# A two-block model layer on one core: softmax in pairs of units, head pairs in array halves, another order of the SSD masks and gates

## What was changed

Scores are reduced with a factor of -scale and a minimum, so the negated score goes straight to the exponential and the separate negation goes. Two units are handled in one step, with one reciprocal for both and four slots for the scores. Units are ordered so that two heads of a pair follow each other; their scores use the two row halves of the array (not in C, whose queries use all rows), and their value products alternate between the column halves. The first layer's weight subtractions during attention go from GpSimd to VectorE. In the SSD stage the lowering and raising of two heads is interleaved, two masks stand one convolution earlier, and the last four gate blocks and three subtractions go from the merge to the end of the SSD stage.

```diff
+        SOFT = 4
+        stat = sb("stat", [P, 3, SOFT])
@@ att_pe
-                if step < n:
-                    if step >= AHEAD:
-                        pe.wait_ge(att_biased, A.sets + step - AHEAD + 1)
-                    scores(pe, step, bank[step % AHEAD]).then_inc(att_scores, 1)
+                if step < n and step % A.together == 0:
+                    biased = step + A.together - AHEAD
+                    if biased > 0:
+                        pe.wait_ge(att_biased, A.sets + biased)
+                    for i in range(A.together):
+                        scores(pe, step + i, bank[(step + i) % AHEAD]).then_inc(att_scores, 1)
@@ att_dve
-                    link(dve.tensor_tensor_reduce(out=A.s[:, i % AHEAD, 0:w], in0=bank[i % AHEAD][:, 0:w], in1=A.bias(u), scale=1.0,
-                                                  scalar=-3e38, op0=ALU.add, op1=ALU.max, accum_out=st[:, 0:1]))
-                    dve.tensor_scalar(st[:, 1:2], st[:, 0:1], -A.scale, None, ALU.mult).then_inc(att_biased, 1)
+            def bias(i):
...
+                if i >= SOFT:
+                    dve.wait_ge(att_probs, A.first + (i - SOFT) // A.parts + 1)
+                dve.tensor_tensor_reduce(out=A.s(i)[:, 0:w], in0=bank[i % AHEAD][:, 0:w], in1=A.bias(u), scale=-A.scale, scalar=3e38,
+                                         op0=ALU.add, op1=ALU.min, accum_out=stat[:, LEAST, i % SOFT:i % SOFT + 1]).then_inc(att_biased, 1)
...
+            for step in range(0, n + AHEAD + 5, 2):
+                for i in (step, step + 1):
+                    if i in between:
+                        between[i](dve)
+                    if i < n:
+                        bias(i)
+                i = step - 2
                 if 0 <= i < n:
...
+                    dve.wait_ge(att_exp, A.sets + i + 2)
+                    link(dve.reciprocal(stat[:, SHARE, pair], stat[:, TOTAL, pair]))
...
+                    probs(i)
+                    probs(i + 1)
@@ att_act
-                    act.activation(s, s, ACT.Exp, bias=st[:, 1:2], scale=A.scale, accum_out=st[:, 2:3]).then_inc(att_exp, 1)
+                    act.activation(s, s, ACT.Exp, bias=stat[:, LEAST, j:j + 1], scale=-1.0, accum_out=stat[:, TOTAL, j:j + 1]).then_inc(att_exp, 1)
+        def unit(u):
+            return u // 4, u // 2 % 2, u % 2
@@ head_values
-                    last = pe.matmul(o[:, q0:L], v[:, k, HD * h:HD * h + HD], PT[:, h % 2, k, q0:L], start=k == 0, stop=k == n - 1)
+                    for s in range(2):
+                        h = 2 * blk + s
+                        last = pe.matmul(bank[4 + blk % 2][64 * s:64 * s + 64, q0:L], v[:, k, HD * h:HD * h + HD], PT[:, h % 3, k, q0:L],
+                                         start=k == 0, stop=k == n - 1)
@@ na_proj_dve, na_scores_of
-            if hf == 0:
-                link(dve.memset(qz, 0.0))
-                return pe.matmul(b[:, :], qz[:, h // 2, h % 2, qt * P:(qt + 1) * P], kT[:, h // 2, :], start=True, stop=True)
+                p = slice(64 * side, 64 * side + 64)
+                return pe.matmul(b[:, :], q_na[p, blk, qt * P:(qt + 1) * P], kT[p, blk, :], start=True, stop=True)
@@ programs of the engines
-                att_dve(dve, NA[hf], NA[hf].hooks[1])
+                att_dve(dve, NA[hf], NA[hf].hooks[1], between=na_splits_dve(hf))
-                for name in next_splits(hf):
-                    split_lower_pool(pool, name)
@@ ssd_act
-            def decay_heads(g, first, last):
-                for r in range(first, last):
-                    decay_head(GH * g + r)
+            def decay_pair(g, blk):
+                n = GH * g + 2 * blk
+                lower_decay(n)
+                lower_decay(n + 1)
+                raise_decay(n)
+                raise_decay(n + 1)
@@ ssd_dve
                 convolve(g, 3)
                 if g:
                     gate_heads(g - 1, 0)
+                    mask_heads(g - 1, 4, 6)
                 convolve(g, 4)
                 if g:
                     gate_heads(g - 1, 1)
-                    mask_heads(g - 1, 4, 6)
+                    mask_heads(g - 1, 6, 8)
                 convolve(g, 5)
                 if g:
                     gate_heads(g - 1, 2)
                     if g > 1:
                         normalise(g - 2)
-                    mask_heads(g - 1, 6, 8)
                     gate_heads(g - 1, 3)
...
             normalise(g)
+            dve.wait_ge(lo_made, SPLIT.index("na_0"))
+            for u in range(3):
+                split_lower(dve, f"na_{u}")
@@ ssd_pe, merge_pe
             squares_sum(pe, g, (2, 3))
+            for i in range(12, GATES):
+                gates(i)
...
-            feat_groups(pe, "gates", EARLY_GATES, hT, 0, L, GROUP["gates"] + EARLY_GATES, 16 - EARLY_GATES)
@@ merge_act
-            act.activation(gT[:, 0:EARLY_GATES, :], gT[:, 0:EARLY_GATES, :], ACT.Sigmoid)
+            act.activation(gT[:, :, :], gT[:, :, :], ACT.Sigmoid).then_inc(gates_opened, 1)
```

More of the change, by code:

```diff
@@ L942, in build @@
         AHEAD = 3
-        stat = sb("stat", [P, AHEAD, 4])
+        SOFT = 4
+        stat = sb("stat", [P, 3, SOFT])
+        LEAST, TOTAL, SHARE = range(3)
         counted = {"sets": 0, "units": 0, "values": 0}
@@ L959, in build @@
             before_bias = staticmethod(lambda dve, i: None)
+            together = 2
         def att_pe(pe, A, scores, value, between={}):
@@ L987, in att_dve @@
             n = A.units * A.parts
[L988 to L999, removed]
-                    link(dve.tensor_tensor_reduce(out=A.s[:, i % AHEAD, 0:w], in0=bank[i % AHEAD][:, 0:w], in1=A.bias(u), scale=1.0,
-                                                  scalar=-3e38, op0=ALU.add, op1=ALU.max, accum_out=st[:, 0:1]))
-                    dve.tensor_scalar(st[:, 1:2], st[:, 0:1], -A.scale, None, ALU.mult).then_inc(att_biased, 1)
-                i = step - 1
-                if 0 <= i < n:
[L1005 to L1022, removed]
@@ new lines, in bias @@
+            def bias(i):
+                A.before_bias(dve, i)
+                u, w = i // A.parts, A.width(i // A.parts)
+                dve.wait_ge(att_scores, A.sets + i + 1)
+                if i >= SOFT:
+                    dve.wait_ge(att_probs, A.first + (i - SOFT) // A.parts + 1)
+                dve.tensor_tensor_reduce(out=A.s(i)[:, 0:w], in0=bank[i % AHEAD][:, 0:w], in1=A.bias(u), scale=-A.scale, scalar=3e38,
+                                         op0=ALU.add, op1=ALU.min, accum_out=stat[:, LEAST, i % SOFT:i % SOFT + 1]).then_inc(att_biased, 1)
@@ new lines, in probs @@
+            def probs(i):
+                u, w = i // A.parts, A.width(i // A.parts)
+                e, pr, share = A.s(i)[:, 0:w], A.pr[:, u % AHEAD, 0:w], stat[:, SHARE, i % SOFT:i % SOFT + 1]
+                if i % A.parts == A.parts - 1 and u >= AHEAD:
+                    dve.wait_ge(att_turned, A.first + u - AHEAD + 1)
+                if A.parts == 1:
+                    dve.tensor_scalar(pr, e, share, None, ALU.mult).then_inc(att_probs, 1)
+                elif i % 2 == 0:
+                    link(dve.tensor_scalar(lam_of[1][:, 0:w], e, share, None, ALU.mult))
+                else:
+                    dve.scalar_tensor_tensor(pr, e, share, lam_of[1][:, 0:w], ALU.mult, ALU.add).then_inc(att_probs, 1)
@@ new lines, in att_dve @@
+            for step in range(0, n + AHEAD + 5, 2):
[5 more added lines that the diff above has]
+                i = step - 2
+                if 0 <= i < n:
+                    pair = slice(i % SOFT, i % SOFT + 2)
+                    dve.wait_ge(att_exp, A.sets + i + 2)
+                    link(dve.reciprocal(stat[:, SHARE, pair], stat[:, TOTAL, pair]))
+                    if A.parts == 2:
+                        second = stat[:, SHARE, i % SOFT + 1:i % SOFT + 2]
+                        link(dve.tensor_tensor(second, second, lam_of[0], ALU.mult))
+                    probs(i)
+                    probs(i + 1)
+                for i in (step - AHEAD - 4, step - AHEAD - 3):
+                    if 0 <= i < n and i % A.parts == A.parts - 1:
+                        after(dve, i // A.parts)
@@ L1042, in att_act, with head_of @@
                     act.copy(A.turned(u), A.turned_bank(u)[:, 0:k * P].rearrange("p (k q) -> p k q", q=P)).then_inc(att_copied, 1)
+        def unit(u):
+            return u // 4, u // 2 % 2, u % 2
+        def head_of(u):
+            blk, qt, side = unit(u)
+            return 2 * blk + side
         def head_values(A, v, PT, heads, causal, first, store):
             def value(pe, u):
-                h, qt = u // 2, u % 2
-                if qt == 0:
+                blk, qt, side = unit(u)
+                if qt == 0 or side == 0:
                     return
-                blk, side = h // 2, h % 2
                 pe.wait_ge(att_copied, A.first + u + 1)
-                if side == 0 and blk >= 2:
+                if blk >= 2:
                     pe.wait_ge(att_stored, first // 2 + blk - 1)
-                n = A.width(1) // P
```

(111 more changed lines are left out.)

21 lines of the change are left out of this document (6 added, 15 removed).

## What the kernel has to compute

```python
# every attention, per head and block of 128 queries
s = einsum('qd,kd->qk', q, k) * scale + bias_or_mask
p = softmax(s, axis=-1)
o = p @ v
# A only: the difference of two maps
a = softmax(s0) - lam * softmax(s1)

# SSD, per group of 8 heads and direction
seg = a_cs[..., :, None] - a_cs[..., None, :]
Lm = exp(where(lower, seg, -inf))
y = einsum('ls,rls,srp->lrp', C @ B.T, Lm, x) + carried_state_part
u = y * silu(z); u = u * rsqrt(mean(u * u) + eps)      # over a group
mix = (sigmoid(g_na) * (o_na @ w_na) + sigmoid(g_ssd) * (y_ssd @ w_ssd)) @ w_out
```

## The kernel as it stood

| what | value |
|---|---|
| median of 3 runs | 2547.0 us (2546.7 to 2548.48) |
| profiled execution, its own time | 2545.38 us |
| its span | 2543.6 us |
| mean granted TensorE clock | 0.884 |
| TensorE busy over the span | 2012.9 us (79%) |
| VectorE, ScalarE, GpSimd busy | 872.5, 707.4, 265.3 us |
| first layer's attention, two halves | about 127 to 166 and 232 to 277 us |
| SSD stage | about 277 to 627 us |
| merge | about 628 to 740 us |
| experts | about 770 to 1700 us |
| attentions A and B | about 1818 to 1868 us |
| attention C | about 2232 to 2268 us |
| share of the chain that ended last | PE 53%, DMA 32%, DVE 8%, ACT 4%, issue 2% |

### Profiler output for the unedited kernel

The page is one execution under the profiler, slowest core; times in us unless marked ns, Lnnn a source line. Parts: engine busy times, 40 slices in busy tenths (PEclk is TensorE's granted clock), DMA queues, the critical chain, the costliest instruction groups (busy, mean ns, idle before and its releaser), DMA issues.

```text
span 2543.6 us, 27613 instructions
## 1 busy us (share of the span) xinstructions
PE 2012.9 (79%) x11128; PEld 1264.0 (50%) x11128; DVE 872.5 (34%) x1659; ACT 707.4 (28%) x1229; POOL 265.3 (10%) x240
## 2 busy tenths in 40 slices
PE   5999998888977566665666666667879999998998
PEld 3766876667962111111111111116749974657984
DVE  3353476775661000000000000005646542555642
ACT  3243355566431000000000000004434431353531
POOL 2020144435011000000000000001010000120000
PEclk8999899999988887778777787878889998998998
DMA  7644043344656999999999999993415553304552
GB/s 273 208 145 141 27 118 98 92 132 125 198 197 272 428 428 428 429 429 429 428 428 428 429 428 429 428 414 111 140 34 166 191 198 125 133 17 141 183 182 103
DMA packets 186913, 618.99 MB, mean 243 GB/s; under 512 B 9008, under 2 KB 112816, under 8 KB 162240
## 3 DMA queue, kind: packets, MB, share of 16 engines
q1 hardware_dynamic: 174944, 597.93, 60.4%
q10 hardware_dynamic: 9520, 11.54, 1.6%
q0 software_dynamic: 2352, 8.19, 1.0%
HBM read 616.52 MB, written 1.11 MB: 243 GB/s over the span
## 4 chain that ended last, share of the span: by engine, by line
PE 53%; DMA 32%; DVE 8%; ACT 4%; issue 2%; SPq 0%; ACTq 0%; DVEq 0%
DMA ring<-in_w_eup 11%; DMA ring<-in_w_edown 11%; PE bank L484 10%; PE bank L486 10%; PE bank L485 10%; DMA ring<-in_w_egate 10%; PE bank L2020 4%; PE bank L2210 2%; PE bank L2037 2%; PE bank L1059 2%; DVE work L1629 2%; PE bank L573 2%; PE bank L544 2%; PE bank L1174 1%; ACT work L1478 1%
## 5 line engine op out<-in xcount | busy, mean ns | idle before, releaser
L2020 PE MATMUL bank<-ring,work 128*32 128x512 f32 x2048 | 317.4, 752 | 218.9 <-DMA ring<-in_w_eup 138.3
L466 POOL TENSOR_TENSOR ring_parts<-ring,ring_parts 128x512 fp32r<-128x512 f32 x153 | 205.0, 1373 | 1370.4 <-ACT ring_parts L449 1350.7
L2080 DVE TENSOR_TENSOR work<-bank,work 128x512 f32<-128x512 f32 x16 | 11.1, 692 | 892.2 <-PE bank L2020 892.2
L449 ACT CAST ring_parts<-ring 128x2048 fp32r<-128x2048 f32 (+2 forms) x137 | 252.8, 1848 | 177.3 <-DMA ring<-in_w_mlp_out 89.3
L2020 PEld LDWEIGHTS bank<-ring,work 128*32 128x32 f32 x2048 | 63.4, 124 | 463.3 <-issue 176.0
L2037 PE MATMUL bank<-ring,work 128*32 128x512 f32 x1024 | 185.3, 860 | 105.6 <-DMA ring<-in_w_edown 98.8
L455 DVE TENSOR_TENSOR ring_parts<-ring,ring_parts 128x2048 fp32r<-128x2048 f32 x94 | 214.9, 2290 | 146.1 <-ACT ring_parts L449 140.7
L484 PE MATMUL bank<-hT_hi,ring_parts 128*128 128x256 f32 (+1 forms) x576 | 200.1, 347 | 11.0 <-DVEq L296 5.5
L484 PE MATMUL bank<-hn_hi,ring_parts 128*128 128x256 f32 x640 | 186.5, 291 | 10.5 <-DVEq L296 10.5
L485 PE MATMUL bank<-hT_lo,ring_parts 128*128 128x256 f32 (+1 forms) x576 | 190.2, 330 | 0.0
L486 PE MATMUL bank<-hT_hi,ring_parts 128*128 128x256 f32 (+1 forms) x576 | 190.0, 330 | 0.0
(11 more groups left out here) (357 smaller groups left out, 3215.8 us busy)
## 6 DMA issues: line engine op xcount, KB each, us to landing
ring<-in_w_egate SPq DMA_DIRECT2D x64, 2048.0 KB, 16.1
ring<-in_w_eup SPq DMA_DIRECT2D x64, 2048.0 KB, 16.4
ring<-in_w_edown SPq DMA_DIRECT2D x64, 2048.0 KB, 16.6
ring<-in_w_in SPq DMA_DIRECT2D x36, 1024.0 KB, 6.7
ring<-in_w_mlp_in SPq DMA_DIRECT2D x32, 1024.0 KB, 5.3
ring<-in_w_mlp_out SPq DMA_DIRECT2D x32, 1024.0 KB, 5.0
ring<-in_w_ada SPq DMA_DIRECT2D x12, 2048.0 KB, 10.9
ring<-in_w_ab SPq DMA_DIRECT2D x12, 1024.0 KB, 5.1
```

What stands on the lines that cost most here:

```text
L449: act.copy(halves_of(name, ring_parts)[1], halves_of(name, ring)[0]).then_inc(hi_made, 1)
L466: ins = pool.tensor_tensor(lo[:, c:c + PIECE], whole[:, c:c + PIECE], hi[:, c:c + PIECE], ALU.subtract)
L2020: last = pe.matmul(bank[which][32 * n:32 * n + 32, :], xg[:, e2, 2 * c + k2, :], w[:, k2, 512 * n:512 * n + 512], start=c == 0 and k2 == 0 ...
```

## Measured

Run time stayed within half a per cent, down by 0.27%.

| what | before | after |
|---|---|---|
| median of 9 runs each | 2546.65 us | 2538.82 us (2532.89 to 2544.73) |
| ratio to before, 95% interval | 1 | 0.9973 (0.9964 to 0.9982) |
| profiled execution, span | 2543.6 us | 2540.4 us |
| VectorE busy, GpSimd busy | 872.5, 265.3 us | 847.0, 239.4 us |
| first attention, first half | 39.5 us | 40.4 us |

The change gains 8 us of the 31 us forecast. The stretches in the lower half of the table are differences of starts in the two timelines, each to the start of the stage behind it. The SSD stage and the merge are 15.4 us shorter, and every attention is longer, by 13.1 us in all. A, B and C are the three attentions of the second block.

The account below looks back on a forecast made before the run. With TensorE relieved, the other engines were to pace the first attention; VectorE had some 27 us of work per half. Savings 12 + 12 + 1 + 9 = 34 us gave 2513 us, set to 2516 for clock risk, range 2499 to 2538 us.

Parts of the forecast that it names:

- The attention part: All attentions: first layer's two halves to save 12 us, the later attentions 6 and 3 us.
- TensorE needs about 2.9 us per head, and the other engines set the pace: First layer's attention: array halves take 0.9 us per head off values and 0.9 off scores, from 4.66 us.
- A half of the first attention in 34 us: First layer's attention: each half lasts about 34 us with filling and draining, against 39 and 45; 12 us counted.
- C, the last attention, loses 3 us: Later attention of about 36 us: fewer small VectorE operations and half the value time save 3 us, an estimate.
- A and B, the two other late attentions, lose 6 us: Later attentions of about 50 us: fewer small VectorE operations and half the value time save 6 us, an estimate.
- The array halves overlap: Attention on TensorE: row halves for scores and column halves for values overlap, each saving 0.9 us per head.
- A lower clock of a TensorE with more gaps: TensorE: gaps may lower its granted clock; likeliest time set at 2516 instead of 2513 us.
- Masks ahead of convolutions, 12 us: SSD stage: masking heads 4 and 5 first cuts TensorE's 29.0 us of waits, about 4 us per group, three groups.
- Moved gate blocks, 0 to 1 us gained: SSD stage's end: four gate blocks fill the last norm's wait but uncover the attention output's split; 0 to 1 us.

## Review

### Why the prediction was wrong

The direction was right; the size was not: 31 us less was forecast as the likeliest case, and 7.8 us less was measured (2538.82 against 2546.65 us, ratio 0.9973, interval 0.9964 to 0.9982), just outside the range of 2499 to 2538 us. The kernel is two effects of opposite sign. The SSD and merge part alone takes 2529.9 us, 16 us less than before. The attention part, which was forecast to bring 21 us, costs 8.9 us on top of it.

- **"TensorE needs about 2.9 us per head, and the other engines set the pace": the failed step.** It added busy times and took the fullest engine for the pace, without the order in which TensorE's program now issues its work. VectorE adds the bias of both units of a pair before it scales the pair ahead; TensorE has the turning that needs this scaling ahead of the next scores. So TensorE waits for VectorE at the turning and VectorE then waits for the scores: the two form a ring. The waits of the turning for the scaling rose from 3.1 to 32.0 us (with those of the second map of attention A from 8.3 to 34.2 us). Turning each unit one step later, with the same matmuls, took 30.6 us off the changed kernel (2508.21 us); the waits fell to 12.6 us. This ring is the main cause of the missing gain. A part of its cost comes by way of a lower granted clock, see below.
- **A half of the first attention in 34 us.** The first half took 40.4 us (39.5 before) and 33.5 us with the later turning, so the estimate held once the ring was open, though VectorE's work in the half, put at some 27 us, was 24.44 us. The second half took 46.2 us (44.5 before), and 40.9 us with the later turning: 34 us was too low for it in any case, at a granted clock of 0.83. (From 45 to 34 us is 11 us; the forecast said 10.)
- **C, the last attention, loses 3 us.** It went from 36.4 to 45.7 us. Four units took 5.19 us where they took 4.21 us before, both at full clock. Five periods ran so, which is 4.8 of the 9.3 us; much of the rest lies in 13.2 us in which the granted clock was 0.61, and ring and clock cannot be separated there. With the later turning C took 35.0 us, but its period was 4.20 us, as before. Halving the value products took TensorE's busy time from 33.75 us (of 36.4, with waits of 2.9 us in all) to 27.27 us with the later turning, and waits of 6.5 us for the scaling took the place of the work. So the forecast left out that a less busy TensorE meets the next wait, and even then C gained 1.4 us and not 3.
- **A and B, the two other late attentions, lose 6 us.** They went from 50.0 to 51.2 us, at a granted clock of 0.60 (0.76 before); with the later turning 45.6 us, at 0.66.
- **The array halves overlap.** This was right, for columns and for rows. In the timelines, the scores of two heads took 1.13 us at full clock, where those of one took 1.02 to 1.13 us before, and sixteen value records took 1.95 us, where eight had taken 1.94 us. The sixteen pair-product records of 1.52 us that were read for it are not all of the width of the eight that they were set against: eight have 256 columns and eight 128. No run has the array halves without the units in pairs, so what they bring by themselves is not measured.
- **A lower clock of a TensorE with more gaps.** The risk was real, and a part of it follows from the ring. (The stretch read for it, 277 to 300 us at 0.63, has TensorE busy 22.89 of 23.00 us, so it shows a low clock and no gaps.) In the changed kernel's first half TensorE waited 2.48 us for VectorE, and from 133.4 to 139.8 us its granted clock was 0.50, the lower level of 1.2 GHz (pairs of scores took 2.08 us). With the later turning that half ran at 1.00. In it ring and clock cannot be told apart, since the fall itself lengthens the ring: at full clock a period of four units took 6.62 us, and with the later turning 7.38 and 6.60 us. What an equal clock would have left of the ring's cost there stays open. In the second half the clock was the same with either order (0.82 and 0.83), and the half still fell from 46.2 to 40.9 us; in C the ring was measured in five periods at full clock. But the ring is not the only source: with the later turning the second half still had 0.83, and A and B 0.66, against 1.00 and 0.76 before the change.
- **Masks ahead of convolutions, 12 us.** Alone they brought 9.9 us. The waits for masks went from 33.2 to 1.8 us, while those for GpSimd's subtractions rose from 2.2 to 14.9 us.
- **The paired exponentials were not in the sum.** They brought 10.0 us (2536.07 to 2526.06 us). With the masks alone ScalarE stood idle for 0.44 us between lowering and raising a head, 30 times and 13.2 us in all; lowering the second head fills this gap, and the waits of TensorE for GpSimd fell from 14.9 to 7.8 us. That ScalarE's roundings of weights, which GpSimd's subtractions need, come earlier by this fits both numbers; it was not tested by itself.
- **Moved gate blocks, 0 to 1 us gained.** They cost about 4 us (2526.06 us without, 2529.9 us with). They did fill the wait for the last norm (4.9 us), but three weight subtractions came to stand ahead of the merge's first product, and TensorE waits 6.5 us for it. The rest of the 4 us stays open; the granted clock behind this wait was lower too (0.66 against 0.85 in the lowest ten us).

A rule of the Trainium skill bears on the failed step. Its page "TensorE: Matmul & The Clock Gate", in the section "Architectural detail: the array is 16× 32×32, not 1× 128×128", says that TensorE's queue can pull weight loads ahead of matmuls in flight but that VectorE and ScalarE are strictly first in, first out, and "The mechanism" on the same page of the Trainium skill adds that matmuls are not reordered either. The traces agree: in C's periods at full clock no scores began ahead of the turning that waited 0.92 us in front of them, though the bias work that they needed was done.

### What to carry to other kernels

When two engines hand work back and forth, write down for each the last thing it issues before its next wait, and follow the waits once around: a sum of busy times holds only if every engine has work that doesn't hang on the wait in front. Batching two units on one engine moves its results later by a unit, so the consumer's program may have to be shifted by a step as well; here that was one line, worth 31 us. And a wait removed from TensorE should be followed to the next producer in line, since taking away 31 us of waits for masks brought 10 us, and another 10 us came only when the idle time of ScalarE, which feeds GpSimd, was filled too.

### What the runs showed of the hardware that was not expected

A scaling on VectorE with source and result in SBUF can be held up through several GpSimd instructions in a row. With the first attention's weight subtractions back on GpSimd, two scalings took 6.14 us instead of 0.88 us beside four subtractions of 4.92 us, and they ended 0.29 us after the last of them. That was the worst case: at four other places of that kernel two scalings took 2.48 to 2.96 us beside subtractions. Before the change the worst single scaling had taken 1.56 us beside the same subtractions, so how the two meet matters more here than how much work GpSimd has.
